# Mixer B's biases: summed by VectorE, a unit behind the tops, in place of GpSimd

## The chip, the cores and the metric

The kernel runs on one core of one Trainium2 chip. The metric is the time of one execution on the device, in microseconds (us). TensorE multiplies matrices, VectorE and ScalarE work on columns of 128 partitions, GpSimd is a fourth engine, and SyncE's queue (SP) issues most of the transfers from memory. The profile calls them PE (PEld: its weight loads), DVE, ACT, POOL and SP.

## The reference

Two layers of an encoder run over 768 tokens (a prompt of 512 and a sample of 256) with a model width of 1024. In each layer an RMS norm with shift and scale is followed by one wide projection, whose columns feed three token mixers A, B and C; their gated outputs are projected, merged and added to the input.

Mixer B is a neighbourhood attention with 8 heads of width 64. A query at a place of the grid sees keys in 8 rows and 16 columns around it. A learned table, one value for each head, row offset and column offset, is added to the scores, and keys outside the window get -1e30:

```python
row_off = rs + jnp.arange(kh) - r + NA_KH - 1
bias = rpb_cols[:, row_off].transpose(0, 2, 1, 3)
s = jnp.einsum('bhqd,bhrkd->bhqrk', qr, kr).astype(jnp.float32) * scale + bias[None]
s = jnp.where(col_ok[:, None, :], s, NEG)
p = jax.nn.softmax(s, axis=(-2, -1))
```

## The kernel before

**Units.** The program is one list of units (UNITS, L142), and every engine runs through the same list with its own work for each unit. A unit "q" projects one tile of 128 tokens for one head pair to 384 columns (q, k, v), in 24 matmuls of TensorE: each weight is split into a rounded high part and a rest (w_hi, w_lo), and three of the four products are taken. A head has six units, one for each tile: four of the prompt, two of the sample. Mixers A and B have four such heads h = 0 to 3 each (in B a head stands for two of the reference's heads), C has four heads with three groups. In layer l, A's 24 units come first, then B's 24, then C's. (A, 3, 2) below is A's head 3, tile 2.

**Attention beside the units.** The attention of a tile runs one head behind its projection: while TensorE projects B's head 2, the tiles of B's head 0 and 1 go through scores, softmax and values. `steps` (L283) says in which unit each tile has its scores, its tops, its probabilities turned and its values. In B two tiles go together: their scores are one block in every second unit. The tops of tile t of B's head h stand in a unit of B's head h + 1 or h + 2.

**VectorE in one unit** (L2480 to L2575), in this order: `item_begin` for the unit before (the sum of squares ssq, L2091, which waits for ScalarE's square, and the product with the gains, L2097, which frees TensorE's bank), `tops` (L2146: score plus bias with a running maximum, L2170, then the negated maximum ntop, L2191), `item_end` (three small newton steps, L2118 to L2132, and qk, L2142, which TensorE turns next), `divisors` (L2193: reciprocals and the scaled probabilities, for which ScalarE's exps must be done), `scale_y` (A alone), `low_part` (w_lo, L2472) and, in layer 0, `dot` (L2253).

**ScalarE in one unit**: `take` (square and copy of the projection), `rstds`, `exps`, `take_y`, `copy_probs`, `turn_out` (copies the turned q and k out of TensorE's bank, L1556 to L1560; TensorE's next turn waits for that), then `high_part` (w_hi, L1441), which waits until the weight piece has landed. In which unit a piece is split is fixed ahead (SPLIT_IN, L386): for the two pieces of a head in the third and fourth unit of the head in front; w_lo follows one unit later.

**The biases.** SP loads, for each head, two windows of the table for the prompt (rel_p) and four for the sample (rel_s). GpSimd adds the masks (bf16) to shifted views of them and writes four buffers `bias[0..3]` (L1024 to L1055): part 0 serves the prompt's tiles 0 to 2, part 1 tile 3, parts 2 and 3 the two tiles of the sample. Parts 0 and 1 are four adds of 128 columns each, parts 2 and 3 two adds of 256 columns. Part p of head h > 0 waits until the last tile that reads it from the head before has its tops (`masked`, tiles 2, 3, 4, 5). `bias_ready` tells VectorE's tops, and SP.

**SP's order.** SP works through PIECES, the halves of the weights, in order. In front of the first half of B's heads 2 and 3 and of C's first group it calls `load_biases` for heads 1, 2 and 3, which begins by waiting for part 3 of the head before:

```python
sp.wait_ge(*bias_ready.at((l, h - 1, 3)))
...
if p[2] == "B" and p[3] > 1:
    load_biases(p[1], p[3] - 1)
if p[2:5] == ("C", 0, 0):
    load_biases(p[1], HEADS - 1)
```

Behind these loads it waits until the piece's slot of the ring of four is free (L1010) and issues the piece (L1014). At the end of B (units (B, 3, 4) to (C, 0, 0)) ScalarE and VectorE also move the normed activations to another order (L1531, L2286), and TensorE's first unit of C takes them up one by one.

Of the kernel before, what the change touches and what calls it, by code (L numbers as in the profile page):

```python
# [12 lines left out]
ALU = mybir.AluOpType  # L13
# [3 lines left out]
P = 128  # L17
D = 1024
DEPTH = 2
# [16 lines left out]
HEADS = 4  # L36
# [18 lines left out]
RP = 7 * 31 + 32  # L55
RS = 3 * 31 + 64 + 2
# [85 lines left out]
UNITS = [u for units in LAYER_UNITS for u in units]  # L142
AT = {u: n for n, u in enumerate(UNITS)}
# [107 lines left out]
def narrow(a):  # L251

    return a[1] == "C" and a[3] < GROUPS[0][1]


def by_rows(a):

    return a[1] == "A" or narrow(a)


def b_groups(l):


    return [AT[u] for u in ([("q", l, "B", h, 0, t) for h in range(1, HEADS) for t in (1, 3, 5)]
                            + [("q", l, "C", 0, 0, t) for t in (1, 3, 5)] + [("q", l, "C", 0, 1, t) for t in (1, 3)])]


def paired(a):

    return a[1] == "B"  # L270
# [12 lines left out]
def steps():  # L283


    out = [{} for _ in range(6)]
    for n, a in enumerate(OPENED):
        if a is None:
            continue
        at = [n, n + 1, n + 2] * 2  # L290
        if paired(a):
            groups, p = b_groups(a[0]), 3 * a[2] + a[3] // 2
            at = groups[p:p + 3] + [g + a[3] % 2 for g in groups[p:p + 3]]
        for d, i in zip(out, at):
            d.setdefault(i, []).append(a)
    return out


SCORED, CROSSED, VALUED, TOPPED, COPIED, TAKEN = steps()

PARK_IN = {(l, "A"): AT_TILE[l, "A", HEADS - 1, TILES - 1] + 3 for l in range(DEPTH)}
PARK_IN.update({a[:2]: n for n, taken in TAKEN.items() for a in taken if a[1:] == ("B", HEADS - 1, TILES - 1)})
# [117 lines left out]
def build(nc, x_in, c_in, w, w_gate, w_branch, w_mod, w_strip, w_first, rows, cols, ada_first, rpb, ident_in, sum_in, rope_a, rope_c, mask_c, mask_s, mask_b, lam_c, y):  # L420
    ctx = ExitStack()
    with ctx:
# [3 lines left out]
        def sb(name, shape, dt=F32, offset=None):  # L426
            size = int(np.prod(shape[1:])) * (2 if dt == U16 else 4)
            at = place[0] if offset is None else offset
            t = nc.alloc_sbuf_tensor_at(name, shape, dt, offset=at)
            if offset is None:  # L430
                place[0] += -(-size // 32) * 32
            t_at[name] = at
            return t
# [37 lines left out]
        rel_p = sb("rel_p", [P, 2, RP], F32, slot2)  # L471
        rel_s = sb("rel_s", [P, 2, RS], F32, slot2 + 4 * 2 * 256)
        bias = [sb(f"bias{b}", [P, 2, 256], F32, slot2 + 4 * (2 * (256 + 160) + 512 * b)) for b in range(4)]
# [46 lines left out]
        part = [sb(f"part{b}", [P, HALF], F32, t_at["probs0"] + 4 * HALF * (3 + b)) for b in range(2)]  # L520
# [14 lines left out]
        mc, ms, mb = (t[:].bitcast(BF16) for t in (mc_bits, ms_bits, mb_bits))  # L535
# [39 lines left out]
        def sem(name):  # L575
            return ctx.enter_context(nc.semaphore(name))

        def tally(name, events, unit=1):
            return Tally(sem(name), events, unit)
# [21 lines left out]
        later_in = sem("later_in")  # L601
# [14 lines left out]
        rel_p_in = tally("rel_p_in", [(l, h) for l in layers for h in range(HEADS)], unit=16 * 2)  # L616
        rel_s_in = tally("rel_s_in", [(l, h) for l in layers for h in range(HEADS)], unit=16 * 4)
# [50 lines left out]
        masked = tally("masked", [a for a in ATT if a[1] != "A"])  # L668
# [6 lines left out]
        bias_ready = tally("bias_ready", bias_parts)  # L675
# [130 lines left out]
        def keys_of(kind, t):  # L806
            return 256 if kind in "BC" else GROUPS[group_of(t)][2]
# [210 lines left out]
        @block.gpsimd  # L1018
        def _(pool):
            pool.memset(ones[:], 1.0).then_inc(ones_set, 1)  # L1020
            pool.memset(eps[:], EPS).then_inc(ones_set, 1)
            pool.memset(c_wide[:], 0.0).then_inc(ones_set, 1)

            def biases(l, h):  # L1024

                for part, last in enumerate((2, 3, 4, 5)):
                    if part == 0:
                        pool.wait_ge(*rel_p_in.at((l, h)))
                    if part == 2:
                        pool.wait_ge(*rel_s_in.at((l, h)))  # L1030
                    if h > 0:

                        pool.wait_ge(*masked.at((l, "B", h - 1, last)))
                    for m in range(2):
                        v = (rel_p if part < 2 else rel_s)[:, m, :]
                        mk = mb[:, 0, 32 * part:32 * part + 32] if part < 2 else mb[:, part - 1, :]
                        out = bias[part][:, m, :]
                        if part < 2:
                            for blk in range(2):
                                off = RP - 1 - (16 * blk if part == 0 else 8)  # L1040
                                win = bass.AP(v.tensor, v.offset + off, [v.ap[0], [-1, 16], [-31, 8]])
                                mp = bass.AP(mk.tensor, mk.offset + 16 * blk, [mk.ap[0], [1, 16], [0, 8]])
                                op = pool.tensor_tensor(
                                    out[:, blk * P:(blk + 1) * P].rearrange("p (c k) -> p c k", c=16), win, mp, ALU.add)
                        else:
                            off = RS - 1 - (2 - 2 * (part - 2))
                            win = bass.AP(v.tensor, v.offset + off, [v.ap[0], [-1, 4], [-31, 4], [-4, 16]])
                            mp = bass.AP(mk.tensor, mk.offset, [mk.ap[0], [16, 4], [0, 4], [1, 16]])
                            op = pool.tensor_tensor(out.rearrange("p (r k c) -> p r k c", r=4, k=4), win, mp, ALU.add)
                    op.then_inc(*bias_ready.inc((l, h, part)))  # L1050

            pool.wait_ge(later_in, 16 * 4)
            for n, u in enumerate(UNITS):
                if u[0] == "q" and u[5] == 5 and (u[2] == "B" or u[2:4] == ("A", 3)) and u[2:4] != ("B", 3):
                    biases(u[1], (u[3] + 1) % HEADS)  # L1055

        @block.tensor
        def _(pe):
# [876 lines left out]
        def _(dve):  # L1935
# [210 lines left out]
            def tops(a):  # L2146
# [43 lines left out]
                dst = ntop[:, n % 4, 0:1] if kind == "C" else ntop[:, n % 4, :]  # L2190
                dve.tensor_scalar(dst, src, -1.0, None, ALU.mult).then_inc(*ntop_ready.inc(a))  # L2191

            def divisors(a):  # L2193
                l, kind, h, t = a
                i = ATT_AT[a]
                keys = keys_of(kind, t)
                n = 1 if kind == "C" else 2
                dve.wait_ge(*exp_ready.at(a))
                dve.reciprocal(rden[:, i % 4, 0:n], den[:, i % 4, 0:n]).then_inc(*rden_ready.inc(a))
                dve.wait_ge(*rden_ready.at(a))  # L2200
                if narrow(a):
                    return
                if kind != "A":
                    for m in range(n):
                        part = probs[i % 2][:, 512 * m:512 * m + keys] if kind == "B" else probs[i % 2][:, 0:keys + 256]
                        op = dve.tensor_scalar(part, part, rden[:, i % 4, m:m + 1], None, ALU.mult)
                    op.then_inc(*weight_ready.inc(a))
                else:
                    dve.scalar_tensor_tensor(out=mix[:, i % 4, :], in0=rden[:, i % 4, 1:2], scalar=lam[:, 3:4],
                                             in1=den[:, i % 4, 0:1], op0=ALU.mult, op1=ALU.mult  # L2210
                                             ).then_inc(*mix_ready.inc(a))
                    dve.wait_ge(*mix_ready.at(a))
                    pr = probs[i % 2]
                    dve.scalar_tensor_tensor(out=pr[:, 0:keys], in0=pr[:, 512:512 + keys],
                                             scalar=mix[:, i % 4, 0:1], in1=pr[:, 0:keys], op0=ALU.mult,
                                             op1=ALU.add).then_inc(*weight_ready.inc(a))
# [263 lines left out]
            for n, u in enumerate(UNITS):  # L2480
                l = u[1]
                a0, a1, a2, a3, u1, u2, u3 = near(n)
                if u == LAYER_UNITS[l][0]:
                    norm(l)
                    if l == 0:
                        dve.wait_ge(consts_in, 16 * 2)
                if u == ("q", 0, "B", 0, 0, 0):
                    dve.wait_ge(later_in, 16 * 4)
                if u == ("q", l, "C", 0, 0, 0):
                    for i in MOVES[u[2:]]:  # L2490
# [51 lines left out]
                    low_part(LOW_IN[n])  # L2542
                for a in TOPPED.get(n, ()):
                    divisors(a)
                if a2 is not None and by_rows(a2):
                    scale_y(a2)
                if n in LOW_IN and u[0] != "a" and not (u[0] == "z" and u[2] == "C"):
# [187 lines left out]
```

## Time and profile before

| | us |
|---|---|
| median of 3 runs (lowest, highest) | 2323.67 (2323.22, 2325.91) |
| the profiled execution | 2324.93 |
| its span in the trace | 2323.1 |

| engine | busy us | share of the span | instructions |
|---|---|---|---|
| PE | 2279.5 | 98% | 15260 |
| PEld | 2134.2 | 92% | 15260 |
| DVE | 1680.4 | 72% | 4632 |
| ACT | 1118.4 | 48% | 3067 |
| POOL | 57.0 | 2% | 103 |

Matmuls are pipelined and their ends are modelled, so PE counts as busy where it is merely filled. The chain that ended last is PE for 83%, DVE for 9%, ACT for 4% of the span. Mixer A's units of layer 0 end at about 192 us, B's run from there to about 339 us; in layer 1 they stand some 1140 us later. A row of a timeline gives the start, the duration (overlapping its neighbours in the engine's pipeline), and in brackets the idle time in front of it with what ended it.

### The profile page before, as it was taken

Reading aid. Unit: us, or ns where it says so; the run is one execution under the profiler, and the core shown is the slowest. Engines: PE = TensorE matmul, PEld = TensorE weight load, DVE = VectorE, ACT = ScalarE, POOL = GpSimd, SP = SyncE. Lnnn points to the kernel's source line nnn. Section 1 sums busy time; section 2 is a strip of 40 time slices with the busy share of each in tenths; the row PEclk is TensorE's granted clock in tenths of the full one; section 3 lists DMA queues with packets and bytes.
Section 4 is the critical chain, followed back from the end, with each engine's and each line's share of the span. In section 5 each row is a group of like instructions: output and inputs, shape, how many; then the busy total and the mean of one; then the engine's idle time right before and its main releaser. Section 6 shows DMA issues by size and latency. Waiting matters only on the chain.

```text
span 2323.1 us, 41879 instructions
## 1 busy us (share of the span) xinstructions
PE 2279.5 (98%) x15260; PEld 2134.2 (92%) x15260; DVE 1680.4 (72%) x4632; ACT 1118.4 (48%) x3067; POOL 57.0 (2%) x103
## 2 busy tenths in 40 slices
PE   7999999999999999999999999999999999999999
PEld 5888989999998999999888899899999989999998
DVE  7898888777765666676578867777877656576772
ACT  5667565444444443334356765754444354343440
POOL 0000110000000000000001002100000000000000
PEclk9999999999999999999999999999999999999999
DMA  7311321111113233221521121121111223333223
GB/s 284 117 55 53 126 80 60 59 57 60 56 58 110 76 123 119 92 98 62 171 80 35 43 75 44 58 83 60 56 57 36 83 88 112 106 113 97 87 91 118
DMA packets 77179, 199.76 MB, mean 86 GB/s; under 512 B 12080, under 2 KB 33200, under 8 KB 74544
## 3 DMA queue, kind: packets, MB, share of 16 engines
q1 hardware_dynamic: 58512, 162.43, 20.5%
q10 hardware_dynamic: 18464, 34.66, 4.2%
q8 instruction: 123, 2.02, 0.4%
q14 instruction: 80, 0.66, 0.1%
HBM read 176.07 MB, written 18.88 MB: 84 GB/s over the span
## 4 chain that ended last, share of the span: by engine, by line
PE 83%; DVE 9%; ACT 4%; issue 3%; DMA 2%; SPq 0%; ACTq 0%; DVEq 0%
PE ps_proj L1063 51%; PE ps_score L1107 10%; PE ps_pt L1107 8%; PE ps_pt L1256 2%; PE ps_score L1240 2%; PE ps_score L1224 1%; PE ps_pv L1292 1%; PE ps_pv L1273 1%; DVE top L2162 1%; DMA y_part<-parked 1%; PE ps_tr L1307 1%; PE ps_tr L1308 1%; PE ps_pv L1286 1%; ACT probs L1684 1%; ACT act_hi L1531 1%
## 5 line engine op out<-in xcount | busy, mean ns | idle before, releaser
L1063 PE MATMUL ps_proj<-w_hi,act_hi 128*128 128x384 f32 x1824 | 633.2, 347 | 3.5 <-ACT act_hi L1531 2.3
L1063 PE MATMUL ps_proj<-w_hi,act_lo 128*128 128x384 f32 x1824 | 612.6, 336 | 0.0
L1063 PE MATMUL ps_proj<-w_lo,act_hi 128*128 128x384 f32 x1824 | 612.3, 336 | 0.0
L1063 PEld LDWEIGHTS ps_proj<-w_hi,act_hi 128*128 128x128 f32 x1824 | 343.1, 188 | 8.7 <-ACT act_hi L1531 6.0
L1063 PEld LDWEIGHTS ps_proj<-w_lo,act_hi 128*128 128x128 f32 x1824 | 343.6, 188 | 0.0
L1063 PEld LDWEIGHTS ps_proj<-w_hi,act_lo 128*128 128x128 f32 x1824 | 342.8, 188 | 0.0
L2091 DVE TENSOR_REDUCE ssq<-square 128x2 f32<-128x256 f32 (+1 forms) x228 | 95.4, 418 | 185.0 <-ACT square L1629 183.9
L1629 ACT ACTIVATE square<-ps_proj 128x256 f32<-128x256 f32 x228 | 88.1, 386 | 257.5 <-PE ps_proj L1063 257.4
L2472 DVE TENSOR_TENSOR w_lo<-w_raw,w_hi 128x1536 fp32r<-128x1536 f32 (+3 forms) x105 | 169.1, 1611 | 21.0 <-ACT w_hi L1441 20.3
L1441 ACT ACTIVATE w_hi<-w_raw 128x1536 fp32r<-128x1536 f32 (+2 forms) x104 | 144.2, 1386 | 43.8 <-DMA w_raw<-in_w 20.4
L2380 DVE TENSOR_TENSOR s_lo<-s_raw,s_hi 128x512 fp32r<-128x512 f32 x224 | 150.5, 684 | 1.8
L1787 ACT ACTIVATE s_hi<-s_raw 128x512 fp32r<-128x512 f32 x224 | 130.6, 619 | 14.0 <-DVE s_raw L2370 13.9
L1651 ACT ACTIVATE rstd_ln<-ssq,eps 128x2 f32<-128x2 f32 (+1 forms) x240 | 71.4, 298 | 126.5 <-DVE ssq L2091 126.5
L1107 PE MATMUL ps_score<-act_hi,s_hi 128*128 128x384 f32 x384 | 128.9, 336 | 0.0
L1107 PE MATMUL ps_score<-act_hi,s_lo 128*128 128x384 f32 x384 | 128.4, 334 | 0.0
L1063 PE MATMUL ps_proj<-yz_hi,wb_hi 128*128 128x384 f32 x384 | 128.4, 334 | 0.0
L1107 PE MATMUL ps_score<-act_lo,s_hi 128*128 128x384 f32 x384 | 128.4, 334 | 0.0
L1063 PE MATMUL ps_proj<-yz_hi,wb_lo 128*128 128x384 f32 x384 | 128.3, 334 | 0.0
L1063 PE MATMUL ps_proj<-yz_lo,wb_hi 128*128 128x384 f32 x384 | 128.3, 334 | 0.0
L1737 ACT ACTIVATE kept<-ps_score 128x384 f32<-128x384 f32 x64 | 31.4, 490 | 181.7 <-PE ps_score L1107 163.4
L2142 DVE TENSOR_TENSOR qk<-turned,newton 128x256 f32<-128x256 f32 x192 | 82.2, 428 | 26.0 <-PE ps_tr L1308 2.1
L2097 DVE TENSOR_TENSOR gained<-ps_proj,row 128x256 f32<-128x256 f32 x232 | 96.3, 415 | 0.7 <-ACT qkv L1634 0.5
(264 smaller groups left out, 5078.6 us busy)
## 6 DMA issues: line engine op xcount, KB each, us to landing
w_raw<-in_w SPq DMA_DIRECT2D x80, 768.0 KB, 5.6
s_raw<-in_w_gate SPq DMA_DIRECT2D x96, 256.0 KB, 3.2
w_raw<-in_w SPq DMA_DIRECT2D x24, 512.0 KB, 3.6
wb_raw<-in_w_branch SPq DMA_DIRECT2D x24, 512.0 KB, 3.7
w_ada<-in_w_mod SPq DMA_DIRECT2D x6, 1536.0 KB, 7.6
first_ada<-in_w_first SPq DMA_DIRECT2D x8, 1024.0 KB, 13.0
w<-in_w_gate SPq DMA_DIRECT2D x32, 256.0 KB, 3.8
strip<-in_w_strip ACTq DMA_DIRECT2D x15, 512.0 KB, 3.7
```

The costliest lines, as they stand in the source:

```text
L1063: op = pe.matmul(out, sta[s](k), mov[m](k), start=(k == 0 and n == 0), stop=(k == chunks - 1 and n == 2))
L1107: op = pe.matmul(sum_bank(u), (s_hi, s_lo)[s][i][:, k, :], moved_in(x, m)[:, k, :], start=opens and k == 0 and n == 0, stop=k == HK - 1 an ...
L1240: op = pe.matmul(ps_score[:, c0:c0 + keys], q, k, start=True, stop=True)
L1441: act.activation(w_hi[b][:, c0:n], w_raw[b][:, c0:n], ACT.Copy).then_inc(*w_hi_ready.inc(p))
L1629: act.activation(square[:], made(u, 0, 256), ACT.Square).then_inc(*sq_ready.inc(u))
L1651: act.activation(rstd_ln[:, 0:segs], squares_of(u), ACT.Ln, bias=eps[:], scale=1.0 / d).then_inc(*ln_ready.inc(u))
L1787: act.activation(s_hi[i][:], s_raw[i][:], ACT.Copy).then_inc(*s_hi_ready.inc((g, c)))
L2091: dve.tensor_reduce(squares_of(u), square[:].rearrange("p (s d) -> p s d", s=segs), AX.X, ALU.add).then_inc(*ssq_ready.inc(u))
L2097: dve.tensor_tensor(gained[:], made(u, 0, 256), gains, ALU.mult).then_inc(*dve_read.inc(u))
L2142: dve.tensor_tensor(qk[:].rearrange("p (s d) -> p s d", s=segs), src[:].rearrange("p (s d) -> p s d", s=segs), r, ALU.mult).then_inc(*qk_r ...
L2380: dve.tensor_tensor(s_lo[i][:], s_raw[i][:], s_hi[i][:].bitcast(F32), ALU.subtract).then_inc(*s_lo_ready.inc((g, c)))
L2472: return dve.tensor_tensor(w_lo[b][:, c0:c1], w_raw[b][:, c0:c1], w_hi[b][:, c0:c1].bitcast(F32), ALU.subtract)
```

## The change

GpSimd's function and its loop are taken out. VectorE gets a function `biases(l, h, part)`, which makes one part in two adds of 256 columns (the two blocks of parts 0 and 1 become a dimension of the view), with the same waits. A table BIASES_IN says in which unit: for head 0 in the units (A, 3, 2) to (A, 3, 5), one part each; for heads 1 to 3 one unit behind the one in which tile 2, 3, 4 or 5 of the head before has its tops. Inside the unit the call stands behind `divisors` and in front of `scale_y` and `low_part`. VectorE's wait for the masks (later_in) moves from (B, 0, 0) to (A, 3, 2). SP's code stays as it is.

```diff
@@ -297,6 +297,15 @@
 
 
 SCORED, CROSSED, VALUED, TOPPED, COPIED, TAKEN = steps()
+
+BIASES_IN = {}
+for _l in range(DEPTH):
+    for _part in range(4):
+        BIASES_IN[AT["q", _l, "A", HEADS - 1, 0, 2 + _part]] = [(_l, 0, _part)]
+for _n, _atts in TOPPED.items():
+    for _a in _atts:
+        if _a[1] == "B" and _a[2] < HEADS - 1 and _a[3] >= 2:
+            BIASES_IN.setdefault(_n + 1, []).append((_a[0], _a[2] + 1, _a[3] - 2))
 
 PARK_IN = {(l, "A"): AT_TILE[l, "A", HEADS - 1, TILES - 1] + 3 for l in range(DEPTH)}
 PARK_IN.update({a[:2]: n for n, taken in TAKEN.items() for a in taken if a[1:] == ("B", HEADS - 1, TILES - 1)})
@@ -1020,39 +1029,6 @@
             pool.memset(ones[:], 1.0).then_inc(ones_set, 1)
             pool.memset(eps[:], EPS).then_inc(ones_set, 1)
             pool.memset(c_wide[:], 0.0).then_inc(ones_set, 1)
-
-            def biases(l, h):
-
-                for part, last in enumerate((2, 3, 4, 5)):
-                    if part == 0:
-                        pool.wait_ge(*rel_p_in.at((l, h)))
-                    if part == 2:
-                        pool.wait_ge(*rel_s_in.at((l, h)))
-                    if h > 0:
-
-                        pool.wait_ge(*masked.at((l, "B", h - 1, last)))
-                    for m in range(2):
-                        v = (rel_p if part < 2 else rel_s)[:, m, :]
-                        mk = mb[:, 0, 32 * part:32 * part + 32] if part < 2 else mb[:, part - 1, :]
-                        out = bias[part][:, m, :]
-                        if part < 2:
-                            for blk in range(2):
-                                off = RP - 1 - (16 * blk if part == 0 else 8)
-                                win = bass.AP(v.tensor, v.offset + off, [v.ap[0], [-1, 16], [-31, 8]])
-                                mp = bass.AP(mk.tensor, mk.offset + 16 * blk, [mk.ap[0], [1, 16], [0, 8]])
-                                op = pool.tensor_tensor(
-                                    out[:, blk * P:(blk + 1) * P].rearrange("p (c k) -> p c k", c=16), win, mp, ALU.add)
-                        else:
-                            off = RS - 1 - (2 - 2 * (part - 2))
-                            win = bass.AP(v.tensor, v.offset + off, [v.ap[0], [-1, 4], [-31, 4], [-4, 16]])
-                            mp = bass.AP(mk.tensor, mk.offset, [mk.ap[0], [16, 4], [0, 4], [1, 16]])
-                            op = pool.tensor_tensor(out.rearrange("p (r k c) -> p r k c", r=4, k=4), win, mp, ALU.add)
-                    op.then_inc(*bias_ready.inc((l, h, part)))
-
-            pool.wait_ge(later_in, 16 * 4)
-            for n, u in enumerate(UNITS):
-                if u[0] == "q" and u[5] == 5 and (u[2] == "B" or u[2:4] == ("A", 3)) and u[2:4] != ("B", 3):
-                    biases(u[1], (u[3] + 1) % HEADS)
 
         @block.tensor
         def _(pe):
@@ -2190,6 +2166,31 @@
                 dst = ntop[:, n % 4, 0:1] if kind == "C" else ntop[:, n % 4, :]
                 dve.tensor_scalar(dst, src, -1.0, None, ALU.mult).then_inc(*ntop_ready.inc(a))
 
+            def biases(l, h, part):
+
+                if part == 0:
+                    dve.wait_ge(*rel_p_in.at((l, h)))
+                if part == 2:
+                    dve.wait_ge(*rel_s_in.at((l, h)))
+                if h > 0:
+
+                    dve.wait_ge(*masked.at((l, "B", h - 1, 2 + part)))
+                for m in range(2):
+                    v = (rel_p if part < 2 else rel_s)[:, m, :]
+                    mk = mb[:, 0, 32 * part:32 * part + 32] if part < 2 else mb[:, part - 1, :]
+                    out = bias[part][:, m, :]
+                    if part < 2:
+                        win = bass.AP(v.tensor, v.offset + RP - 1 - 8 * part,
+                                      [v.ap[0], [0 if part else -16, 2], [-1, 16], [-31, 8]])
+                        mp = bass.AP(mk.tensor, mk.offset, [mk.ap[0], [16, 2], [1, 16], [0, 8]])
+                        op = dve.tensor_tensor(out.rearrange("p (b c k) -> p b c k", b=2, c=16), win, mp, ALU.add)
+                    else:
+                        off = RS - 1 - (2 - 2 * (part - 2))
+                        win = bass.AP(v.tensor, v.offset + off, [v.ap[0], [-1, 4], [-31, 4], [-4, 16]])
+                        mp = bass.AP(mk.tensor, mk.offset, [mk.ap[0], [16, 4], [0, 4], [1, 16]])
+                        op = dve.tensor_tensor(out.rearrange("p (r k c) -> p r k c", r=4, k=4), win, mp, ALU.add)
+                op.then_inc(*bias_ready.inc((l, h, part)))
+
             def divisors(a):
                 l, kind, h, t = a
                 i = ATT_AT[a]
@@ -2484,7 +2485,7 @@
                     norm(l)
                     if l == 0:
                         dve.wait_ge(consts_in, 16 * 2)
-                if u == ("q", 0, "B", 0, 0, 0):
+                if u == ("q", 0, "A", HEADS - 1, 0, 2):
                     dve.wait_ge(later_in, 16 * 4)
                 if u == ("q", l, "C", 0, 0, 0):
                     for i in MOVES[u[2:]]:
@@ -2542,6 +2543,8 @@
                     low_part(LOW_IN[n])
                 for a in TOPPED.get(n, ()):
                     divisors(a)
+                for b in BIASES_IN.get(n, ()):
+                    biases(*b)
                 if a2 is not None and by_rows(a2):
                     scale_y(a2)
                 if n in LOW_IN and u[0] != "a" and not (u[0] == "z" and u[2] == "C"):
```

## Rows read from the trace of the kernel before

**Rows 1.** The page's busy time and share of each engine
```profile
PE 2279.5 (98%) x15260; PEld 2134.2 (92%) x15260; DVE 1680.4 (72%) x4632; ACT 1118.4 (48%) x3067; POOL 57.0 (2%) x103
```
**Rows 2.** Busy time by stretch: window, length, PE, PEld, DVE, ACT, POOL
```profile
235.00:320.00 85.00, 85.00 (x579) 79.22 (x579) 72.48 (x250) 50.31 (x173) 13.93 (x24) 1.00 0.35 115
```
**Rows 3.** The chain of waits in mixer A, layer 0: start, length, what
```profile
107.35 0.33 DVE ssq L2091
...
114.40 0.33 DVE ssq L2091
...
123.96 0.33 DVE ssq L2091
```
**Rows 4.** Groups of GpSimd's instructions: busy us, mean ns, idle before
```profile
L1043 POOL TENSOR_TENSOR bias<-rel_p,mask_b_sb 128x128 f32<-128x128 f32 x64 | 30.5, 510 | 1368.8 <-DMA rel_p<-in_rpb 1021.1 <-DVE top L2170 347.7
L1049 POOL TENSOR_TENSOR bias<-rel_s,mask_b_sb 128x256 f32<-128x256 f32 x32 | 26.0, 837 | 62.7 <-DVE top L2170 62.7
```
**Rows 5.** VectorE's timeline in B, beside a part of GpSimd and without
```profile
269.14 0.81 DVE L2118 SCALAR_TENSOR_TENSOR newton<-ssq,rstd 128x4 f32<-128x4 f32 x1
...
275.48 0.15 DVE L2118 SCALAR_TENSOR_TENSOR newton<-ssq,rstd 128x4 f32<-128x4 f32 x1
```
**Rows 6.** TensorE's timeline in mixer A of layer 1: its idle times
```profile
1266.52 0.30 PE L1299 MATMUL ps_pt<-ident,y_tok 128*128 128x128 f32 x1 [0.90 <-DVE y_tok L2231]
...
1293.04 1.13 PE L1240 MATMUL ps_score<-qkv 64*128 64x512 f32 x4 [0.31 <-ACT qkv L1560]
```
**Rows 7.** Groups of VectorE's instructions, shapes apart
```profile
L2105 DVE TENSOR_TENSOR turned<-gained,rope_c_sb 128x256 f32<-128x256 f32 x144 | 61.2, 425 | 4.9
```
**Rows 8.** VectorE's timeline in A's head 3, layer 0
```profile
173.50 0.42 DVE L2091 TENSOR_REDUCE ssq<-square 128x4 f32<-128x256 f32 x1 [0.57 <-ACT square L1629]
...
187.64 0.41 DVE L2091 TENSOR_REDUCE ssq<-square 128x4 f32<-128x256 f32 x1
```
**Rows 9.** Timelines: GpSimd's part 3 of head 1, VectorE's divisors next unit, both layers
```profile
269.11 1.62 POOL L1049 TENSOR_TENSOR bias<-rel_s,mask_b_sb 128x256 f32<-128x256 f32 x2 [3.93 <-DVE top L2170]
...
276.93 0.62 DVE L2206 TENSOR_SCALAR probs<-probs,rden 128x256 f32<-128x256 f32 x2
...
1408.67 1.62 POOL L1049 TENSOR_TENSOR bias<-rel_s,mask_b_sb 128x256 f32<-128x256 f32 x2 [3.11 <-DVE top L2170]
...
1417.33 0.62 DVE L2206 TENSOR_SCALAR probs<-probs,rden 128x256 f32<-128x256 f32 x2
```
**Rows 10.** SP's timeline: the two pieces behind the windows
```profile
274.37 0.93 SPq L1014 DMA_DIRECT2D w_raw<-in_w  x2
...
1450.05 0.93 SPq L1014 DMA_DIRECT2D w_raw<-in_w  x2
```
**Rows 11.** Landing times of w_raw: pieces from 180, at 274.4, at 1450.0
```profile
DMA to landing us min/median/max: 4.2/5.3/6.7
...
DMA to landing us min/median/max: 4.9/4.9/4.9
...
DMA to landing us min/median/max: 6.5/6.5/6.5
```
**Rows 12.** ScalarE's timeline: the first piece rounded
```profile
282.39 1.50 ACT L1441 ACTIVATE w_hi<-w_raw 128x1536 fp32r<-128x1536 f32 x1
...
1458.58 1.50 ACT L1441 ACTIVATE w_hi<-w_raw 128x1536 fp32r<-128x1536 f32 x1
```
**Rows 13.** Timelines after it: VectorE's tops, ScalarE's copy, TensorE's turn
```profile
286.48 0.06 DVE L1937 MEMSET fence<- 128x1 f32 x1 [1.54 <-issue]
...
289.68 0.29 ACT L1558 ACTIVATE qkv<-ps_tr 128x128 f32<-128x128 f32 x1
...
291.05 0.27 PE L1307 MATMUL ps_tr<-ident,qk 128*128 128x128 f32 x1
```
**Rows 14.** The chain of waits at the passage to C, layers 1 and 0
```profile
1461.13 1.54 issue
...
346.66 1.32 PE ps_proj L1063 x6
```

## Prediction

> **What bounds the kernel now.** I read the page's busy shares first, then the busy time by stretch, then the chain of waits, and last the timelines of the engines where the chain leaves TensorE. TensorE is busy for 98% of the span, VectorE for 72%, GpSimd for 2% [rows 1]; in mixer B's stretch TensorE is busy for 85.00 of 85.00 us [rows 2]. So what an engine saves there is worth nothing unless TensorE waits for it. Two stretches differ. In A's heads the chain runs from one VectorE unit to the next (a unit of that engine begins with the ssq of L2091) [rows 3], and at the passage from B to C it runs through VectorE's tops and ScalarE's moves of the activations.
>
> **What is removed.** GpSimd's 64 adds of 128 columns at 510 ns and 32 of 256 columns at 837 ns are 56.5 us [rows 4]. They are off the chain, but VectorE slows beside them: the first newton step takes 0.81 us while GpSimd adds and 0.15 us a unit later, when it does not [rows 5]. The Trainium skill (SBUF — State Buffer, Who interferes with whom) says that a VectorE instruction with two SBUF inputs is held off by a GpSimd instruction that reads SBUF, for that whole instruction; by that alone the relief could reach the 56.5 us, an estimate, and the chain rows below show far less of it. In B I count this relief as nothing, since TensorE covers it (24 of the 32 parts). Head 0's four parts are different: GpSimd sums them in a lump, beside a unit of A.
> - Layer 0: the unit with the lump lasts 123.96 - 114.40 = 9.56 us on the chain, the one before it 114.40 - 107.35 = 7.05 us [rows 3]. The gain is 2.5 us; it can be 0 if another engine is late there, and not more.
> - Layer 1: the same lump, but TensorE takes the chain back soon. It idles 0.90 us behind the lump and 0.31 us at the point where it takes over [rows 6], so the gain is at most 1.2 us. I take 1.2.
>
> **What is added to VectorE.** 64 adds of 256 columns. No such add is in the trace. The nearest row is VectorE's product with a repeated table, 256 columns with four dimensions, 425 ns [rows 7], and two in a row start 0.34 us apart (0.62 us for a pair of 256-column instructions, end included [rows 9]); from above GpSimd's 837 ns [rows 4], from below 0.34 us. I take 0.35 us of VectorE each, 0.7 us a part, because the product is the same kind on the same engine.
> - Head 0's parts stand in units (A, 3, 2) to (A, 3, 5). In layer 0 the chain is VectorE's there. The first part finds 0.57 us of idle in front of the next ssq, so 0.13 us is left; the next two find none (the ssq at 187.64 stands without an idle entry) and cost 0.7 us each [rows 8]. The fourth comes when TensorE has taken over. Sum 1.5 us. In layer 1 TensorE already bounds these units: 0.
> - The parts of heads 1 to 3 cost 0.7 us a unit, and the contention that goes is about as much: 0.
>
> **What is moved: the signal that SP waits for.** SP, in order, waits for part 3 of a head's biases, then issues six loads of the next head's windows, and only behind these two weight pieces (L1000 to L1014): behind head 1's biases those of B's head 3, behind head 2's those of C's first group. It waits so four times, twice a layer. GpSimd did part 3 at once behind the tops; VectorE does it one unit later and behind that unit's divisors. Nothing else covers this: ScalarE rounds the first of the pieces (high_part, w_hi) at a fixed place, the end of the third unit of the group in front, and behind it on that engine stand the next square, the exps and the copies out of TensorE's turns.
> - Head 1, layer 0. GpSimd ends at 269.11 + 1.62 = 270.73. The next unit's divisors begin at 276.93 and hold 0.54 us before the next instruction starts, so part 3 ends at 277.47 + 0.34 + 0.43 = 278.24 [rows 9]: 7.5 us later. The piece's issue goes from 274.37 to 281.9 [rows 10], its landing with 4.9 us [rows 11] to 286.8. ScalarE wants it at 282.39 [rows 12]: a wait of 4.4 us. Square, ssq, gained and tops follow late by as much, less the idle that VectorE has in front of the tops (1.54 us plus 0.33 us, with the gap behind gained about 2.0 us in all); so the exps and the copy of the turned q and k are 2.4 us late. That copy ends at 289.68 + 0.29 and TensorE's next turn, which waits for it, stands at 291.05, 1.1 us behind it [rows 13]. TensorE loses 4.4 - 2.0 - 1.1 = 1.3 us.
> - Head 2, layer 0: the same pattern 35.8 us on (issue 310.17, landing 5.0 us, wanted at 318.19): a wait of 4.5 us. VectorE's idle in front of these tops is 1.65 us. What is left, 2.85 us, stands on the chain, which from these tops on is VectorE and ScalarE without TensorE up to 346.66; 0.1 us of idle is on the way. Loss 2.7 us.
> - Layer 1. Part 3 ends 8.3 us later there: 1408.67 + 1.62 against 1417.33 + 0.54 + 0.77 [rows 9], as nothing holds GpSimd up in front and a unit is as long. The landings are slower too. Head 1 (issue 1413.95, landing 6.1 us, wanted at 1422.77): a wait of 5.6 us, less 1.65 and 1.45 us: 2.5 us. Head 2: issue 1450.05 + 8.3 [rows 10], landing 6.5 us [rows 11], 1464.9 against 1458.58 [rows 12]: a wait of 6.3 us, less the idle of 1.54 us and the 0.1 us around it on the chain [rows 14], less 0.1 us as in layer 0: 4.5 us.
>
> Of other moves: head 0's part 3 is now done at about 193 in place of 121, and SP asks for it at about 192 and then has nothing to load before 232; nothing waits. VectorE's new waits are for loads that landed long before, and for its own tops.
>
> **The sum.** Losses 1.3 + 2.7 + 2.5 + 4.5 = 11.0 us, plus 1.5 us; gains 2.5 + 1.2 = 3.7 us. Net 8.8 us. The profiled execution took 2324.93 us (its span 2323.1 us and 1.8 us around it), so 2333.7; the median is 1.26 us lower, and I forecast 2323.67 + 8.8 = 2332.5 us, slower by 0.4%.
>
> **Bounds.** Landing: pieces landed in 4.2 us at the quickest [rows 11]; with that the four losses are 0.6 + 1.9 + 0.6 + 2.2 = 5.3 us, and the sum 5.3 + 1.5 - 3.7 = 3.1 us. If a piece lands with its neighbour, 1.4 us later, they are 16.7 us. Adds at 0.82 us: each part 1.6 us, so A's units in layer 0 cost 4.2 instead of 1.5 us, layer 1's some 2 us, and each queue loss grows by 1 us: 9 us on top, 2341.
>
> **Rivals.**
> 1. The queue's lateness is hidden: not slower. Place: the four w_hi of rows 12; price: all of the 11.0 us; it decides if the piece lands before ScalarE is there, or TensorE's lead covers the delay. For it: SP's wait for part 3 is long before (36 us) and nothing suffered. Against it: from signal to landing are 3.6 us of issuing and 4.9 us, and only 4.1 us lie between 278.24 and 282.39. Time: 2323.67 - 3.7 + 1.5 = 2321.5, not slower.
> 2. TensorE, the fullest engine, decides alone: what is moved between VectorE, GpSimd and SP in B changes nothing and A's gain and cost cancel. For it: 85.00 of 85.00 us. Against it: the chain leaves TensorE in A and at the passage [rows 3, 14]. Time: 2323.7. The Trainium skill (Perfetto Trace Analysis, Identifying the Most-Contended Engine) would have one improve the most contended engine first, TensorE being judged by the busy share of its weight loads (92% here, above all others [rows 1]); by that rule this rival is the likely one, and the rows agree with it inside B only.
> 3. The loads come quickly (nearer 4.2 us): the losses shrink to 5 to 7 us. For it: the spread of landings [rows 11]. Against it: the same windows are in front of the pieces in the queue as before. Time: 2327.
> 4. The adds are dear (0.8 us, by the steps of minus 31 elements in the window): VectorE becomes late in A too. For it: GpSimd needs 837 ns. Against it: VectorE's other strided forms. Time: 2341.
>
> **Chances.** The forecast (2329 to 2337) 0.53; rival 1 0.10; rival 2 0.06; rival 3 0.17; rival 4 (2337 to 2345) 0.14. The range 2325 to 2340 leaves out rivals 1 and 2 and the far part of rival 4, 0.2 together; the forecast's own range is 2329 to 2337. This kernel's measurement tells 0.2% (4.6 us) from no change: slower takes the forecast, rival 4 and a small part of rival 3, 0.70; same takes rivals 1 and 2 and most of 3, 0.28; faster, which would need more than all the gains together, 0.02.
>
> **What would show it.** Right: in the waits, ScalarE's w_hi waiting for the landing of w_raw four times, 4 to 6 us each, in B's heads 2 and 3; SP's L869 waiting for VectorE in place of GpSimd; TensorE idle for 1 to 3 us at the turns right after; newton steps of 0.15 us everywhere in B; 64 adds of about 0.4 us; a unit of A in layer 0 of 7.05 instead of 9.56 us. Wrong: no wait of w_hi on a landing in B (rival 1), such waits without an idle TensorE (rival 2), adds near 0.8 us (rival 4).

## The result, and the profile after

The changed kernel takes 2340.7 us (median of 6 runs, 2337.78 to 2343.46) against 2323.44 us of the kernel before beside it: the ratio is 1.0074 (95% interval 1.0062 to 1.0086), 17.3 us slower. The prediction said slower by 8.8 us, 2332.5, with a range up to 2340.0: the sign and the queue's four places were right, the size was half of what came. The profiled execution is the longest of the six (2343.46 us, span 2341.7 us, against 2323.1 us before), so the two traces stand 18.6 us apart where the medians are 17.3.

The page's busy times, against [rows 1] (same columns):

```profile
PE 2287.5 (98%) x15260; PEld 2139.9 (91%) x15260; DVE 1687.4 (72%) x4696; ACT 1117.4 (48%) x3067; POOL 0.7 (0%) x7
```

GpSimd is nearly empty, VectorE has 64 instructions more, and TensorE, with the same 15260 matmuls, is busy 8.0 us longer. No share says where 17 us went. The groups of VectorE's sums, in place of GpSimd's [rows 4] (busy us, mean ns, idle time in front):

```profile
L2186 DVE TENSOR_TENSOR bias<-rel_p,mask_b_sb 128x256 f32<-128x256 f32 x32 | 18.7, 625 | 0.0
L2191 DVE TENSOR_TENSOR bias<-rel_s,mask_b_sb 128x256 f32<-128x256 f32 x32 | 18.5, 619 | 0.0
```

So an add is 0.62 us by itself, not 0.43 as the product of [rows 7]. The 64 are 37.2 us, yet VectorE is only 7.0 us busier. Without its sums it is busy for 1655.4 us, 25.0 us less than before, nearly all of it in the newton steps: beside GpSimd they had taken that much longer. (For the other 5 us the sums overlap their neighbours.) In the waits SP's window loads now wait for VectorE's sums (what waited for what: us in total, times, longest):

```profile
SPq L878 <- DVE bias L2191: 163.9, 6, 45.8
```
ScalarE's timeline has the first rounding of each pair of pieces in B; in [rows 12] it had no wait:

```profile
286.44 1.49 ACT L1417 ACTIVATE w_hi<-w_raw 128x1536 fp32r<-128x1536 f32 x1 [3.74 <-DMA w_raw<-in_w]
...
326.32 1.49 ACT L1417 ACTIVATE w_hi<-w_raw 128x1536 fp32r<-128x1536 f32 x1 [5.09 <-DMA w_raw<-in_w]
...
1437.12 1.48 ACT L1417 ACTIVATE w_hi<-w_raw 128x1536 fp32r<-128x1536 f32 x1 [6.99 <-DMA w_raw<-in_w]
...
1479.24 1.48 ACT L1417 ACTIVATE w_hi<-w_raw 128x1536 fp32r<-128x1536 f32 x1 [7.76 <-DMA w_raw<-in_w]
```

SP's timeline shows why, against [rows 10]: the pieces go out at 281.40 in place of 274.37, behind a signal that came at 277.78 in place of 270.75 (the first line is from before).

```profile
270.75 1.23 SPq L869 DMA_DIRECT2D rel_p<-in_rpb  x2
...
277.78 1.23 SPq L878 DMA_DIRECT2D rel_p<-in_rpb  x2
279.05 2.31 SPq L883 DMA_DIRECT2D rel_s<-in_rpb  x4
281.40 0.93 SPq L1023 DMA_DIRECT2D w_raw<-in_w  x2
```

And TensorE's timeline shows what ScalarE's wait did (before, the turn of [rows 13] at 291.05 had no idle time in front):

```profile
292.03 0.33 PE L1283 MATMUL ps_tr<-ident,qk 128*128 128x128 f32 x1 [1.69 <-ACT qkv L1534]
...
328.92 0.44 PE L1039 MATMUL ps_proj<-w_hi,act_hi 128*128 128x384 f32 x1 [1.90 <-DVE gained L2073]
...
331.92 0.48 PE L1283 MATMUL ps_tr<-ident,qk 128*128 128x128 f32 x1 [1.40 <-ACT qkv L1534]
...
1439.72 0.44 PE L1039 MATMUL ps_proj<-w_hi,act_hi 128*128 128x384 f32 x1 [1.92 <-DVE gained L2073]
...
1442.73 0.48 PE L1283 MATMUL ps_tr<-ident,qk 128*128 128x128 f32 x1 [1.69 <-ACT qkv L1534]
...
1481.84 0.45 PE L1039 MATMUL ps_proj<-w_hi,act_hi 128*128 128x384 f32 x1 [2.69 <-DVE gained L2073]
...
1484.84 0.47 PE L1283 MATMUL ps_tr<-ident,qk 128*128 128x128 f32 x1 [1.69 <-ACT qkv L1534]
```

Something else is in the busy time by stretch (window, length, PE, PEld, DVE, ACT, POOL, granted clock): behind three of the four stalls TensorE ran at half its clock, 1.2 GHz.

```profile
293.00:296.00 3.00, 3.00 (x19) 3.00 (x19) 2.65 (x13) 1.95 (x8) 0.00 (x0) 1.00 0.00 0
330.00:334.00 4.00, 2.60 (x9) 2.09 (x9) 3.51 (x9) 3.68 (x12) 0.00 (x0) 0.50 0.01 4
1442.00:1446.00 4.00, 3.27 (x11) 3.28 (x12) 3.82 (x12) 2.99 (x8) 0.00 (x0) 0.57 0.00 0
1485.00:1490.00 5.00, 5.00 (x17) 5.00 (x18) 4.45 (x16) 3.95 (x13) 0.00 (x0) 0.50 0.00 0
```

**A ledger.** TensorE turns q and k once a unit (L1307 before, L1283 after), so the difference of the two kernels' turns, unit by unit, says where time is lost. "After" minus "before" goes as follows. It is -0.73 us when A's lump begins in layer 0 (there every other trace of this record is 0.7 to 3.5 us ahead of the one of before, so that part is of the execution); -3.39 when the lump is over, -0.88 behind head 0's sums; 1.04 behind the first stall, 6.64 behind the second and the passage to C. Some 0.8 us come between the passage and layer 1's lump (in the other runs -0.2 to 1.6 us, whichever engine sums, so they are not put down to the change). In layer 1 it goes from 7.46 to 6.09 (lump) and 7.24 (sums), 12.78 behind the third stall, 19.13 behind the fourth, and 18.6 at the end of the span. So the lump's end gained 2.66 + 1.37 us, head 0's sums cost 2.51 + 1.15, and the four stalls 1.9, 5.6, 5.5 and 6.4 = 19.4 us.

### The profile page after: what moved, and what is told of

Same layout as the page of the kernel before. It is cut to its first block, busy times and chain, and to the rows that moved or that the text cites. A ratio compares the mean times of both kernels' runs of the same rounds, so it can differ in the third digit from the quotient of the medians.

```text
span 2341.7 us, 41844 instructions
## 1 busy us (share of the span) xinstructions
PE 2287.5 (98%) x15260; PEld 2139.9 (91%) x15260; DVE 1687.4 (72%) x4696; ACT 1117.4 (48%) x3067; POOL 0.7 (0%) x7
## 4 chain that ended last, share of the span: by engine, by line
PE 81%; DVE 9%; ACT 4%; issue 3%; DMA 3%; SPq 0%; ACTq 0%; DVEq 0%
PE ps_proj L1039 49%; PE ps_score L1083 10%; PE ps_pt L1083 8%; PE ps_pt L1232 2%; PE ps_score L1216 2%; PE ps_score L1200 1%; PE ps_pv L1268 1%; PE ps_pv L1249 1%; DVE top L2138 1%; DMA w_raw<-in_w 1%; PE ps_tr L1283 1%; ACT probs L1660 1%; PE ps_tr L1284 1%; DMA y_part<-parked 1%; ACT w_hi L1417 1%
```

## The experiments

Theory: the price is SP's late signal, through the pieces behind it. Rival: VectorE's sums themselves. At first the halved clock was counted in with 7.8 us; that part fell.

**1. Pieces ahead of the wait and the windows.** The changed kernel, with SP's order edited:

```diff
-                if p[0] == "q" and p[5] == 0:
-                    if p[2] == "B" and p[3] > 1:
-                        load_biases(p[1], p[3] - 1)
...
                 if p[0] == "q" and p[2:] == ("A", 3, 0, 1):
                     load_biases(p[1], 0)
+                if p[0] == "q" and p[5] == 1:
+                    if p[2] == "B" and p[3] > 1:
+                        load_biases(p[1], p[3] - 1)
...
```

> The changed kernel, but SP issues the two weight pieces of B's head 2, B's head 3 and C's first group ahead of the wait for part 3 and of the six window loads, not behind them. Theory (the queue: pieces come late, TensorE stalls, and its granted clock is halved behind three of the four stalls): on TensorE's turns the four places cost 1.9 + 5.6 + 5.5 + 6.4 = 19.4 us, so the time falls from 2340.7 to about 2321, the four waits of w_hi in B are gone, and the clock is 1.00 in all of B. Rival (the sums themselves load VectorE too much: 48 adds of 0.62 us are 30 us in B): the queue is a small part, and 2330 to 2340 stay.

Measured: 2323.36 us (10 runs), ratio to the kernel before 0.9999 (0.9989 to 1.0008). No w_hi of B waits for a landing, and TensorE loses 0.0, 0.1, 0.0 and 0.2 us at the four places. All 17 us are undone with every sum still on VectorE, so in B the 48 adds cost nothing that can be measured while the pieces are in time. The time is 2 us above the expected 2321, as that took the 19.4 us of the longest execution off the median. Another point was wrong: at the passage of layer 1 the granted clock was below 1.00 here too (0.66 from 1480 to 1485, where the kernel before has 1.00), and it cost at most the 0.2 us.

**2. The same move in the kernel before.** Same edit, GpSimd's sums.

> The kernel before (GpSimd sums), with the same move of the weight pieces ahead of the wait and the window loads. Theory of the queue: GpSimd's signal came early enough for the pieces, so nothing changes, 2323 within 2 us. If pieces that come earlier were a gain of their own (A rival reading of the run beside it), this kernel is faster than 2321 too.

Measured: 2324.29 us, ratio 1.0 (0.9991 to 1.001). Early pieces are no gain of their own; experiment 1 took away a loss.

**3. The sums in the unit of their tops.**

```diff
-            BIASES_IN.setdefault(_n + 1, []).append((_a[0], _a[2] + 1, _a[3] - 2))
+            BIASES_IN.setdefault(_n, []).append((_a[0], _a[2] + 1, _a[3] - 2))
```

> The changed kernel, SP's order as it is, but VectorE sums a part of heads 1 to 3 in the unit of the tops that it waits for, behind that unit's divisors, one unit (about 6 us) earlier. Theory of the queue: part 3 then ends about 2 us behind where GpSimd had it; the pieces landed about 3 us ahead of ScalarE in the kernel before, so no stall: about 2321, the waits of w_hi in B under 1 us, no halved clock. Rival (it is the sums on VectorE, wherever they stand): 2335 to 2341 as in the changed kernel.

Measured: 2324.6 us, ratio 1.0003 (0.9993 to 1.0012). The waits of w_hi are 0.41, 1.51, 0 and 0.71 us and cost 0, 1.3, 0 and 1.0 us of TensorE's turns. One unit was the whole difference between harmless and 17 us, with SP's code untouched. The expectation missed in its details: 2321, waits under 1 us and a clock of 1.00 were put, and the clock was 0.72 from 1480 to 1485.

**4. The signal late, the sums on GpSimd.** The kernel before, with

```diff
                     sp.wait_ge(*bias_ready.at((l, h - 1, 3)))
+                if h > 1:
+                    sp.wait_ge(*weight_ready.at((l, "B", h - 1, 0)))
+                    ...
+                    for i in range(2):
+                        sp.dma_start(late[:, 4 * i:4 * i + 4], ...).then_inc(late_in.sem, 16)
```

> The kernel before, GpSimd sums as ever; only SP's load of the windows for heads 2 and 3 waits longer: for VectorE's divisors of the next unit (the place where the changed kernel has its sums) and for two small loads issued in front (1.2 us), so that the pieces come about 7.8 us later, as in the changed kernel (7.9 us). VectorE gets no add. Theory of the queue: the same four stalls, three of them with the clock halved behind them, about 19 us: 2340 to 2343 (somewhat less if the sums' 1.04 us a unit deepened the stalls: 2335). Rival (the sums on VectorE): 2323.4, unchanged.

So SP also waits for VectorE's divisors of the next unit, and issues two small loads more ahead of the windows. Measured: 2339.88 us, ratio 1.0072 (1.0057 to 1.0087), nearly the changed kernel's. VectorE has no add in it; the lateness alone makes the loss (3.7, 4.3, 6.6 and 4.4 us, 19.0 in all). This run decides against the rival. ScalarE's timeline:

```profile
286.18 1.49 ACT L1451 ACTIVATE w_hi<-w_raw 128x1536 fp32r<-128x1536 f32 x1 [6.51 <-DMA w_raw<-in_w]
...
324.99 1.49 ACT L1451 ACTIVATE w_hi<-w_raw 128x1536 fp32r<-128x1536 f32 x1 [5.67 <-DMA w_raw<-in_w]
...
1435.80 1.49 ACT L1451 ACTIVATE w_hi<-w_raw 128x1536 fp32r<-128x1536 f32 x1 [6.99 <-DMA w_raw<-in_w]
...
1477.18 1.49 ACT L1451 ACTIVATE w_hi<-w_raw 128x1536 fp32r<-128x1536 f32 x1 [5.92 <-DMA w_raw<-in_w]
```

The clock was halved behind two stalls, not three, and how long TensorE idled does not tell which: it idled 1.45 and 1.70 us in the first stall and the clock stayed at 1.00, 0.80 and 1.68 us in the second and it fell.

```profile
293.00:296.00 3.00, 3.00 (x19) 3.00 (x18) 2.90 (x11) 1.89 (x8) 0.97 (x3) 1.00 0.00 0
330.00:334.00 4.00, 3.41 (x12) 3.41 (x13) 3.93 (x13) 2.88 (x9) 0.48 (x2) 0.60 0.00 0
1442.00:1446.00 4.00, 4.00 (x14) 4.00 (x14) 3.86 (x12) 2.89 (x11) 1.39 (x4) 0.50 0.00 0
1485.00:1490.00 5.00, 5.00 (x43) 4.20 (x43) 4.76 (x15) 4.18 (x12) 1.77 (x4) 1.00 0.00 2
```

**5. A smaller delay.** The kernel before, with eight such small loads and no further wait.

> The kernel before, GpSimd sums; SP issues eight small loads in front of the windows of heads 2 and 3 (5.0 us, no other wait), so the pieces come 5.0 us late in place of 7.8. Theory (a delay costs only what is over the cover: the pieces landed 2 to 3 us ahead of ScalarE, VectorE and TensorE have another 2 to 3 us of lead): waits of w_hi of about 2 to 4 us, TensorE idle for under 2 us at one place, no halved clock, 2324 to 2329. Rival (the price is proportional to the delay): 5.0 of 7.9 times 19.4 us, 2335.

Measured: 2326.73 us, ratio 1.0013 (1.0004 to 1.0022). The eight loads took 4.2 to 4.9 us; the pieces left 4.8 and 4.9 us late in layer 0, 4.2 and 4.1 us in layer 1. w_hi waits 1.67, 4.09, 0.32 and 2.19 us and TensorE's turns lose 0, 2.6, 0 and 0.7 us. In TensorE's time w_hi starts 1.8, 4.2, 0.5 and 2.3 us later than before, so about 1.6 us are swallowed at the passage (4.2 - 2.6, 2.3 - 0.7) and at least 1.8 us in B's head 2. More than half of the delay cost 3.3 of 19.4 us: a threshold, not a proportion.

**6. The wait in front, the windows behind.** The changed kernel; SP waits for part 3 ahead of the pieces as ever, but issues the six loads behind them.

> The changed kernel, in which SP still waits for VectorE's part 3 ahead of the two pieces of B's heads 2 and 3 and of C's first group, but issues the six window loads behind the pieces. Theory (the price of the late signal comes through the loads between it and the piece: 3.6 us of issuing, and a landing of 4.9 to 7.5 us behind the windows, where the pieces that go first land in 4.1 us): in layer 0 the pieces land at 277.8 + 4.1 = 281.9 and 316.3 + 4.1 = 320.4, ahead of ScalarE at 282.7 and about 321; in layer 1 at 0.3 us behind it at the most. No stall, the clock 1.00, 2323. Rival (the signal, 7.9 to 8.9 us late, is too late by itself): waits of w_hi of 3 us and more, 2330.

Measured: 2324.12 us, ratio 1.0003 (0.9993 to 1.0012). The late signal without the loads between does no harm (waits of 0, 0, 0.42 and 0.55 us), as the loads without the late signal did none before. It takes both: the loads add 3.6 us of issuing and a slower landing. The clock, expected at 1.00, was 0.66 from 1480 to 1485 here too. SP's timeline of the first place:

```profile
276.30 0.81 SPq L1019 DMA_DIRECT2D w_raw<-in_w  x2
277.15 1.25 SPq L875 DMA_DIRECT2D rel_p<-in_rpb  x2
```

and the landings of its two pieces in the view of that tile:

```profile
DMA to landing us min/median/max: 4.4/5.7/7.0
```

First pieces that go ahead of the windows land in 4.1 to 4.8 us (experiments 1 and 6), those behind them in 4.8 to 7.5 us (24 of them, in six traces, that of before included; mean 6.3).

**7. TensorE kept busy in the stalls.** The changed kernel, in which the projections of the stalled units first repeat their first product (0 to 15 times) into their own bank:

```diff
+                if u[0] == "q" and u[1:4] in filled and u[5] in (3, 4):
+                    for _ in range(filled[u[1:4]][u[5] - 3]):
+                        pe.matmul(out, sta[0](0), mov[0](0), start=True, stop=True)
```

> The changed kernel, in which TensorE repeats the first product of a projection 8 to 15 times (0.17 us each, into the bank that the projection then starts anew) in the units (B, 3, 3) and (B, 3, 4) of both layers, (B, 2, 3) of layer 1 and (B, 2, 4) of both, so that it is busy for as long as it stood idle there (1.7, 1.9 and 1.4, 1.9 and 1.7, 2.7 and 1.7 us). The waits of ScalarE stay. Theory (the halved clock behind three of the stalls follows the idle TensorE and costs about 7.8 us of the 17.3): clock 1.00 in all of B, TensorE's turns late by some 13 us in place of 19.4, 2333. Rival (the clock falls there for another reason, or the time of those stretches is given back at the passage to C): 2340 to 2342.

Measured: 2341.84 us, ratio 1.0081 (1.0067 to 1.0094): no gain, 2333 was wrong. In the stretches behind the stalls the clock did stay up:

```profile
330.00:334.00 4.00, 3.72 (x23) 3.40 (x22) 3.48 (x9) 3.89 (x11) 0.00 (x0) 1.00 0.01 3
1442.00:1446.00 4.00, 4.00 (x25) 4.00 (x24) 3.44 (x16) 2.95 (x13) 0.00 (x0) 1.00 0.00 0
1485.00:1490.00 5.00, 5.00 (x46) 4.20 (x44) 4.58 (x13) 4.30 (x11) 0.00 (x0) 1.00 0.01 3
```

It fell later, at the passage to C (0.66 from 347 to 352 and from 1497 to 1502), where the turns lose nothing more. The four places lose 3.5, 5.7, 3.6 and 6.1 us with waits of w_hi of the same sum (23.7 us against 23.6). The chain of waits of the changed kernel shows why: from the late landing behind stall 2 to 353.31 it has no TensorE in it (start, length, what).

```profile
319.93 6.37 DMA w_raw<-in_w
326.32 0.34 ACT w_hi L1417
...
331.86 1.37 ACT w_hi L1417
...
337.17 1.11 DVE bias L2186 x2
338.28 1.67 DVE w_lo L2473
...
351.57 0.63 ACT act_hi L1507
...
353.31 1.34 PE ps_proj L1039 x6
```

A pair of sums stands on it (337.17) and adds little: experiment 4, with none on VectorE, loses 4.3 us there of a w_hi 6.0 us late, the changed kernel 5.6 of 7.1. Behind stalls 2 and 4 half a clock is paid by an engine that waits for VectorE and ScalarE anyway: in experiment 7 the turn behind the low stretch comes 1.9 and 2.7 us less late than in the changed kernel, and the next one is as late as there to within 0.3 us. Only behind stall 3 the chain is TensorE's; there one turn follows the next in 9.01 us where before it is 7.52: 1.5 us, the clock's price (in experiment 4, where the clock stayed down longer, it is 10.11 us). Whether a busy TensorE wins this back is not shown. Stall 3 lost 3.6 us in place of 5.5, but its w_hi waited 1.4 us less, and its chain is TensorE alone: the 3.6 us are the experiment's own filling, 21 repeats of 0.17 us.

**8. Head 0's sums out of A.** The changed kernel with the pieces first, and

```diff
-        BIASES_IN[AT["q", _l, "A", HEADS - 1, 0, 2 + _part]] = [(_l, 0, _part)]
+        BIASES_IN[AT["q", _l, "B", 0, 0, 2 + _part]] = [(_l, 0, _part)]
```

> The changed kernel with the pieces first (as e1) and head 0's four sums moved from the units (A, 3, 2) to (A, 3, 5) to (B, 0, 2) to (B, 0, 5), where TensorE is the bound. Theory (on TensorE's turns the end of GpSimd's lump was worth 2.7 us in layer 0 and 1.4 in layer 1, and the sums in A's units took 2.5 and 1.1 us back): 2319.5, faster than both kernels. Rival (A's units don't set the end, what is won there is waited out at the next point): 2323.

Measured: 2320.81 us (11 runs), ratio to the kernel before 0.9987 (0.9978 to 0.9996).

**9. The same places, on GpSimd.** The kernel before with the pieces first, and

```diff
+                    if u[2] == "A":
+                        pool.wait_ge(*proj_ready.at(("q", u[1], "B", 0, 0, 2)))
                     biases(u[1], (u[3] + 1) % HEADS)
```

> The kernel before, all sums on GpSimd, the pieces first, and GpSimd's lump for head 0 held back until the projection of (B, 0, 2) is done. Theory (the lump is dear in A's units because it slows VectorE there, and free in B): 2319.5, as e6, so that it is the place and not the engine that counts. Rival (GpSimd's sums cost in B too, through the small instructions of VectorE that they slow): 2322 to 2324, behind e6.

Measured: 2320.71 us (11 runs), ratio 0.9987 (0.9978 to 0.9996). Both versions beat the kernel before by some 3 us (2319.5 was expected of each), and are alike: it is the place of head 0's sums that is worth something, and not the engine. In layer 1 the lump's end is worth 1.4 us in each. In layer 0 it is worth 2.2 us in each, of which 0.9 (VectorE) and 0.6 us (GpSimd) are lost again in B's first units, where A's last attention still runs on VectorE.

## Why the prediction came out short, point by point

- **A's lump: right.** Predicted 2.5 and 1.2 us, measured 2.66 and 1.37; the unit of VectorE went from 9.56 to 7.06 us (ssq at 113.44 and 120.50), and experiment 9 has the gain without a sum on VectorE. By the Trainium skill's rule (SBUF — State Buffer, Who interferes with whom) the contention could reach 56.5 us, an estimate; the trace agrees that it exists (newton steps of 0.81 us beside GpSimd [rows 5], 0.15 to 0.16 us everywhere in B after), it stretched VectorE's other work by 25 us, and 4 us of that were on the path.
- **The size of an add: mis-sized.** 0.35 us was taken, two in a row start 0.52 to 0.57 us apart and a part takes 1.04 to 1.1 us of VectorE in place of 0.7. The nearest row [rows 7] has the same size, but reads its operands in runs of neighbours; here the window is read in steps of 31 or 4 elements, and the other input is a bf16 mask. The Trainium skill (SBUF — State Buffer, Door 1: The DMA port swizzle) says that accesses run at full rate within lines of 16 bytes and pay for each new line; the 0.62 us against 0.43 agree with it, and nothing here isolates it. Head 0's sums therefore cost 2.5 us in place of 1.5 in layer 0, and in layer 1, where 0 was put, 1.15: TensorE now waits there for VectorE's y_tok (0.50 us at 1334.08) and behind it for ScalarE's copy (0.46 us at 1340.42), where before it had no idle time. A as a whole gained 0.4 us and not 2.2.
- **The queue: the mechanism right at each of its four places, its two inputs too low.** This is the step that failed: 11.0 us were put for the four places, 19.4 measured, as the piece was issued and landed later than the sum had it. Taken from the two timelines, in TensorE's own time (each difference less the turns' difference in front of the place):

| | B, head 2, layer 0 | B, head 3, layer 0 | head 2, layer 1 | head 3, layer 1 | sum |
|---|---|---|---|---|---|
| piece issued later: predicted | 7.5 | 7.5 | 8.3 | 8.3 | 31.6 |
| measured | 7.9 | 8.7 | 8.7 | 8.9 | 34.2 |
| its landing: predicted | 4.9 | 5.0 | 6.1 | 6.5 | 22.5 |
| measured | 5.0 | 6.4 | 7.2 | 7.5 | 26.1 |
| wait of w_hi: predicted | 4.4 | 4.5 | 5.6 | 6.3 | 20.8 |
| measured | 3.7 | 5.1 | 7.0 | 7.8 | 23.6 |
| w_hi later than before: measured | 4.9 | 7.1 | 7.1 | 7.9 | 27.0 |
| lost on the turns: predicted | 1.3 | 2.7 | 2.5 | 4.5 | 11.0 |
| measured | 1.9 | 5.6 | 4.0 + 1.5 (clock) | 6.4 | 19.4 |

What ScalarE's lateness of 27.0 us loses is less by 3.0, 1.5, 3.1 and 1.5 us (4.9 - 1.9, and so on); the idle times that the prediction set against it were 3.1, 1.8, 3.1 and 1.8. The cover was read well. Short were the issue (2.6 us) and above all the landings (3.6 us). In the issue some 0.4 us a place are the pair of part 3 itself, 1.17 us where 0.77 was put: in experiment 1, where no piece is late, the signal comes 7.9, 7.9, 8.7 and 8.9 us later than before in TensorE's time. Another 0.8 us at the second place come behind the first stall. The first two waits of w_hi are shorter than its lateness because ScalarE itself came 1.2 and 2.0 us later. The landings were taken from the one trace of before, whose four average 5.6 us. All 24 behind windows (experiment 6) average 6.3, and the changed kernel's four 6.5, in the longest of its executions; by that, 2.5 of the 3.6 us are the luck of the one trace and 1.1 us that of the other. The bound "a piece lands with its neighbour, 1.4 us later", 16.7 us, was the nearer value. Why a landing behind the windows varies by 2.7 us from execution to execution was not tried, and stays open.
- **The clock: not foreseen**, and worth 1.5 us of the 19.4, though TensorE's busy time grew by 8.0 us. Experiment 7 keeps the clock up behind the stalls and gains nothing.
- **The rivals.** 1 (lateness hidden): fell here, but one unit (experiment 3) or six loads (experiment 6) decide it. 2 (TensorE decides alone): fell; the rule of the Trainium skill that went with it (Perfetto Trace Analysis, Identifying the Most-Contended Engine) names TensorE, fullest in both profiles, and the 17 us came through the queue of SP, an engine that computes nothing. 3 (quick loads): fell, the landings were slower. 4 (dear adds, 0.8 us): its time, 2341, came out, and half of its premise (0.62); but experiment 4 gives that time with no add at all. Whoever had gone by the time alone would have settled on it.

## What to carry to other kernels

When work moves between engines, follow its "done" signal into every in-order queue that waits for it, and count what stands behind that wait: here a signal 8 to 9 us later, harmless without the loads, held up two weight pieces behind six small loads and cost 17 us. Order such a queue by when each transfer is needed: with the pieces first, the moved sums cost nothing that could be measured in B (experiment 1). And take a landing time from several executions or from its upper end before a sum depends on it being early.

## What the chip showed that was not expected

- The granted clock fell to 0.50 (1.2 GHz) for some 3 to 7 us behind stalls in which TensorE had stood idle twice, 1.4 to 2.7 us each time, and stayed at 1.00 behind the stall with one idle time of 1.69 us. Experiment 4 has both outcomes after two idle times each, and in experiment 1 it fell at the passage of layer 1 with no late piece (0.66 from 1480 to 1485), so what it goes by is not settled here.
- A 768 KB piece lands in 4.1 to 4.8 us when it goes first and in 4.8 to 7.5 us behind six window loads of the same queue.
- VectorE's add with a window in steps of 31 or 4 elements takes 0.62 us for 256 columns, the same for both forms, where a product without gaps takes 0.43.
